# Differential attention on eight cores: halo queries by head pairs, own queries first, transposes instead of folding products

## The chip, the cores and the metric

The kernel runs as one program on the 8 cores of one Trainium2 chip. Each core computes the output for its own 256 tokens; there is no exchange between cores. The metric is the device time in microseconds of the slowest core. TensorE is called PE in the profile, VectorE DVE, ScalarE ACT, GpSimd POOL, SyncE SP.

## The reference, cut to what matters

Two layers over x of 2048 x 1024 float32. The change is in layer 0, in its differential attention:

```python
s = einsum('bqhcd,bkhcd->bhcqk', q, k) * Dh ** -0.5      # 4 heads, c = 2 parts of 64
mask = key_chunk[None, :] <= q_chunk[:, None]            # chunks of 64 tokens
p = softmax(where(mask, s, -inf))
a = p[:, :, 0] - lam * p[:, :, 1]
o = einsum('bhqk,bkhd->bqhd', a, v)                      # v is 128 wide per head
```

Each head has two softmaxes over the same keys, and their difference weighs v. Beside it layer 0 has a multi-scale pooling. The two together are gated and go through an output projection with RMS norms. Layer 1 is a sliding-window attention over 128 keys. So a core needs layer 0's result for its own 256 tokens and for the 64 before them, the halo.

## The kernel before, in words

**Stages.** `input_projection` computes keys and values of all 2048 tokens and queries, pooling inputs and gates of the core's 320 (64 halo + 256 own), and stores queries, keys, values and gates to DRAM. `attention_and_pooling` reads them back. `layer0_output` is the output projection of layer 0, `layer1` the rest. Each stage gives every engine its instructions in a fixed order; semaphores join them.

**Units.** Attention works through units of 128 query rows. `units` (L932) lists them head by head: `"halo"`, 0, 1. Kinds 0 and 1 are the two blocks of 128 own queries. Such a unit has two parts, one for each softmax; a part has four chunks of up to 512 keys, and each chunk takes two score products, with the high and the low half of the queries (L1230, L1234), into one of four score banks. The last chunk also gets a mask product (L1233). A halo unit has one part (`parts`, L942): its 128 rows are the head's 64 halo queries for softmax 0 and again for softmax 1, and four products per chunk (L1224 to L1227) with zero-padded queries fill both halves. So 80 score chunks are made in all, in 12 units.

**One unit through the engines.** VectorE takes the negated maximum of each span of a chunk (`maxima`, L1132). ScalarE takes the exponentials with their sums (L1069) and frees the bank. VectorE works out the shifts between spans (L1142 to L1147) and, one unit later, the weights (L1156 to L1166). GpSimd multiplies the second part by its weights (L1042); for own units it also scales and joins the last chunk (L1048, L1053). VectorE joins the other three chunks (`join`, L1173). A halo unit is not joined: GpSimd scales its only part, and TensorE's fold products (L1253) turn each tile of 128 x 128 and add its two halves in one step, against `c.fold`, two 64-wide identities above each other. Own units are turned by plain transposes (L1255). ScalarE copies the turned weights to `wt` (L1082). The halo columns of `wt` stand left of the own ones for even heads, right for odd heads.

**Order.** TensorE's loop (L1287 on) has one pass per unit u: in each of four steps it turns a chunk of unit u - 2, scores the next chunk (one chunk ahead), and at the steps in `values_at` multiplies two tiles of 128 keys with V (`values`, L1258). A head's values run from the pass two after its last unit. The last head's remaining tiles follow behind the loop (L1299). VectorE's pass u: maxima of u, weights of u - 1 after the first chunk, shifts of u, joins of u - 1 (L1177 to L1187). ScalarE's pass (L1099): factors of u - 1, exponentials of u, copies of u - 2; an own unit's exponentials wait for the joins of the unit two before where that was an own unit too.

**Loads.** SyncE's queue runs through the projection's steps and issues the loads for attention near its end (L492 to L525): keys of heads 0 and 1 (`load_keys`, in halves), at L511 the halo queries of heads 0 and 1, the own queries of head 0, the second half of the keys of head 1, then own queries of head 1 and the halo queries of heads 2 and 3, and values. The first score waits for both halo and own queries of head 0 (L1209). In attention, keys and values of heads 2 and 3 are loaded when the buffers come free (L1016 to L1022).

**Behind attention.** ScalarE and VectorE split the first four output weights and the pooled part of y (L1117 to L1123, L1192 to L1201), with which TensorE starts the output projection (L1548 to L1550) before the norms of the heads (L1573). The wait for these early weights is at L1555.

Of the kernel before, what the change touches and what calls it, by code (L numbers as in the profile page):

```python
# [27 lines left out]
P = 128  # L28
# [87 lines left out]
def load_halo_queries(sp, c, d, pair):  # L116

    heads = slice(2 * pair, 2 * pair + 2)
# [38 lines left out]
def input_projection(nc, c, a, d):  # L157
# [89 lines left out]
    with ExitStack() as ctx:  # L247
# [128 lines left out]
        def run_sync(sp):  # L376
# [32 lines left out]
            def store_query(i):  # L409
# [4 lines left out]
                for m in range(2):  # L414
                    rows = slice(m * HD, (m + 1) * HD)
                    sp.dma_start(d["q_hi"][:, g, m], hi[rows, HALO:QN]).then_inc(rounded_stored[r % ROUNDS], 16)
                    sp.dma_start(d["halo_hi"][:, g, m, m * HALO:(m + 1) * HALO], hi[rows, 0:HALO]
                                 ).then_inc(rounded_stored[r % ROUNDS], 16)
                sp.wait_ge(rest_ready, r + 1)
                for m in range(2):  # L420
                    rows = slice(m * HD, (m + 1) * HD)
                    sp.dma_start(d["q_lo"][:, g, m], lo[rows, HALO:QN]).then_inc(stored[i % STAGES], 16)
                    sp.dma_start(d["halo_lo"][:, g, m, m * HALO:(m + 1) * HALO], lo[rows, 0:HALO]
# [34 lines left out]
            for i in range(STEPS0):  # L458
# [10 lines left out]
                if i == 9:  # L469
# [11 lines left out]
                    for name in ("halo_hi", "halo_lo"):  # L481
                        sp.dma_start(d[name].rearrange("p h m q -> p h (m q)")[:, :, HALO:3 * HALO],
                                     c.mask_all[HD:P].bitcast(F32).unsqueeze(1).to_broadcast([HD, HEADS, P])).then_inc(loaded, 16)
# [218 lines left out]
        def run_vector(dve):  # L702
# [48 lines left out]
            def lambdas():  # L751
# [7 lines left out]
                dve.tensor_copy(c.fold[0:HD, :], c.ident[0:HD, 0:HD])  # L759
                dve.tensor_copy(c.fold[HD:P, :], c.ident[HD:P, HD:P])  # L760
# [5 lines left out]
                dve.memset(c.lam_halo[0:HD, :], 1.0)  # L766
                dve.wait_ge(lam_exped, 1)
                dve.scalar_tensor_tensor(c.lam[:, 1:2], lam_exp[:, 1:2], LAMBDA_INIT, lam_exp[:, 0:1],
                                         ALU.subtract, ALU.subtract)
                dve.scalar_tensor_tensor(c.lam_halo[HD:P, :], lam_exp[HD:P, 1:2], LAMBDA_INIT, lam_exp[HD:P, 0:1],  # L770
# [146 lines left out]
def attention_and_pooling(nc, c, a, d):  # L917
# [12 lines left out]
    kinds = ("halo", 0, 1)  # L930
    PER = len(kinds)
    units = [(h, kind) for h in range(HEADS) for kind in kinds]  # L932
    UNITS = len(units)
# [8 lines left out]
    def parts(u):  # L942

        return 1 if units[u][1] == "halo" else 2
# [14 lines left out]
    def weight_columns(u):  # L959

        h, kind = units[u]
        if kind == "halo":
            return slice(0, HALO) if h % 2 == 0 else slice(QN, QN + HALO)
        return slice(HALO + kind * P, HALO + (kind + 1) * P)
# [3 lines left out]

    score_base = [NCH * sum(parts(v) for v in range(u)) for u in range(UNITS + 1)]
    mains = [u for u in range(UNITS) if parts(u) == 2]  # L970
    with ExitStack() as ctx:
# [27 lines left out]
        y = first[(UNITS - 3) % 3][:, 0:EARLY * QN].rearrange("p (g t) -> p g t", t=QN)  # L999
        s_bank, t_bank, o_bank = c.bank[0:4], c.bank[4:6], c.bank[6:8]  # L1000

        def probs(u, m):
            return first[u % 3] if m == 0 else second[u % 2]

        def t_view(u, n):
            at, keys = chunk(u, n)
            q = weight_columns(u)
            cols = q.stop - q.start
            return t_bank[n % 2][:, 0:keys // P * cols].rearrange("p (k n) -> p k n", n=cols)

        def run_sync(sp):
# [4 lines left out]
            for g in range(2, HEADS):  # L1016

                sp.wait_ge(scores, score_base[PER * (g - 1)])
# [1258 lines left out]
```

## Time and profile before

| | us |
|---|---|
| median of three runs | 557.57 (557.41 to 561.29) |
| the profiled execution | 559.67 |
| its span on core 5, the slowest | 557.9 |
| spans of cores 0 to 7 | 556.7, 548.5, 549.7, 553.7, 550.4, 557.9, 547.9, 552.4 |
| mean granted TensorE clock, cores 0 to 7 | 0.967, 0.971, 0.972, 0.968, 0.972, 0.967, 0.972, 0.968 |

The profile is of one execution. Its rows are of core 5, with times from the start of that core's span; 1.8 us of the execution lie around the span. A clock of 1.00 is 2.4 GHz. An instruction's duration on TensorE includes time in which the next one already runs, so differences between starts are the better cost. Attention lasts from 269.4 to 395 us.

### The profile page before, as it was taken

To read this page: it belongs to the slowest core of one execution; us is meant where nothing else is said; L and a number is where in the kernel's file an instruction comes from. 1 tells how busy PE (TensorE), PEld (TensorE's weight loads), DVE (VectorE), ACT (ScalarE), POOL (GpSimd) and SP (SyncE) were. 2 spreads that over 40 slices of the span, in tenths; PEclk is the share of its full clock that TensorE was granted. 3 is DMA by queue.
4 is the path that set the end of the run, shared out by engine and by line. 5 is a ranking of instruction groups with operands and counts; after the bars stand their busy time and mean duration, and the time that the engine had idled before them with its cause. 6 is when DMAs were issued, how large, how long until landed. Compare 5 with 4: busy or idle time off the path is not lost.

```text
span 557.9 us, 8384 instructions; the slowest of 8 cores (547.9 to 557.9 us)
## 1 busy us (share of the span) xinstructions
PE 504.5 (90%) x2992; PEld 441.5 (79%) x2992; DVE 354.1 (63%) x674; ACT 284.6 (51%) x674; POOL 173.5 (31%) x204
## 2 busy tenths in 40 slices
PE   2989999999999999999698999997988799897995
PEld 2988889998989899989576868675775699896874
DVE  3698156384758683511398776765446699878663
ACT  4744354334253445221488677776526545676642
POOL 0536104042323241310046353535011046742001
PEclk9989999999999999999798999998999979899899
DMA  7858886256655742569999054200961257833132
GB/s 225 243 189 234 233 248 237 70 181 190 204 166 188 217 148 72 137 152 196 257 212 263 15 135 93 76 14 34 283 219 40 76 153 206 224 122 113 43 110 75
DMA packets 51675, 87.77 MB, mean 157 GB/s; under 512 B 7794, under 2 KB 30450, under 8 KB 51634
## 3 DMA queue, kind: packets, MB, share of 16 engines
q1 hardware_dynamic: 51634, 87.24, 55.5%
q8 instruction: 24, 0.39, 0.3%
q14 instruction: 17, 0.14, 0.1%
HBM read 68.28 MB, written 16.52 MB: 152 GB/s over the span
## 4 chain that ended last, share of the span: by engine, by line
PE 59%; DVE 17%; DMA 7%; ACT 6%; issue 4%; POOL 3%; SPq 3%; ACTq 0%; DVEq 0%; POOLq 0%
PE bank L903 30%; PE bank L1274 5%; PE bank L1230 3%; DMA in_w_raw<-in_w_in 3%; DMA stock<-q_lo 2%; PE bank L1234 2%; DVE stock L1876 2%; PE bank L1253 2%; DVE heads L1889 2%; DVE da_neg_max L1132 2%; PE bank L1548 1%; PE bank L1255 1%; PE bank L1550 1%; PE bank L1549 1%; DVE da_first L1173 1%
## 5 line engine op out<-in xcount | busy, mean ns | idle before, releaser
L690 POOL TENSOR_TENSOR in_stage<-in_direct,in_rotated 128x256 f32<-128x256 f32 (+1 forms) x36 | 33.6, 934 | 143.4 <-DVE in_rotated L788 112.4
L903 PE MATMUL bank<-in_hn_lo,stock 128*128 128x256 f32 x256 | 72.7, 284 | 0.0
L602 ACT ACTIVATE in_rounded<-in_stage 128x256 fp32r<-128x256 f32 (+1 forms) x36 | 15.2, 422 | 103.2 <-POOL in_stage L690 91.8
L1132 DVE TENSOR_REDUCE da_neg_max<-bank 128x1 f32<-128x512 f32 (+1 forms) x96 | 50.9, 573 | 26.4 <-PE bank L1227 15.5
L903 PE MATMUL bank<-in_hn_hi,stock 128*128 128x256 f32 x256 | 49.0, 289 | 2.3 <-DVE in_u L724 2.3
L903 PE MATMUL bank<-stock,in_hn_lo 128*128 128x512 f32 x128 | 50.6, 396 | 0.0
L1069 ACT ACTIVATE da_first<-bank,da_neg_max 128x512 f32<-128x512 f32 (+2 forms) x56 | 34.3, 620 | 29.2 <-DVE da_neg_max L1132 29.1
L903 PEld LDWEIGHTS bank<-in_hn_lo,stock 128*128 128x128 f32 x256 | 48.9, 191 | 0.1
L903 PE MATMUL bank<-second_home,stock 128*128 128x256 f32 x256 | 47.6, 282 | 0.5 <-issue 0.5
L106 PE MATMUL bank<-hn_hi,stock 128*128 128x256 f32 (+1 forms) x144 | 44.7, 310 | 1.9 <-DVE hn_lo L1506 1.6
L108 PE MATMUL bank<-hn_hi,stock 128*128 128x256 f32 (+1 forms) x144 | 43.7, 304 | 0.0
L107 PE MATMUL bank<-hn_lo,stock 128*128 128x256 f32 (+1 forms) x144 | 43.7, 303 | 0.0
L903 PEld LDWEIGHTS bank<-in_hn_hi,stock 128*128 128x128 f32 x256 | 41.1, 194 | 2.6 <-DVE stock L531 2.5
L903 PE MATMUL bank<-stock,in_hn_hi 128*128 128x512 f32 x128 | 40.2, 395 | 1.0 <-DVE stock L531 1.0
L903 PEld LDWEIGHTS bank<-second_home,stock 128*128 128x128 f32 x256 | 40.1, 188 | 0.7 <-issue 0.6
L903 PE MATMUL bank<-in_hn_hi,in_w_hi 128*128 128x320 f32 (+1 forms) x96 | 31.1, 324 | 10.3 <-DVE in_hn_lo L709 10.3
L903 PE MATMUL bank<-stock,second_home 128*128 128x512 f32 x128 | 39.9, 393 | 0.0
L1042 POOL TENSOR_SCALAR da_second<-da_second,da_weight 128x512 f32<-128x512 f32 (+2 forms) x40 | 25.6, 661 | 43.7 <-DVE da_weight L1164 43.7
L531 DVE TENSOR_TENSOR in_w_lo<-in_w_raw,in_w_hi 128x1024 fp32r<-128x1024 f32 (+1 forms) x13 | 14.9, 1143 | 30.5 <-ACT in_w_hi L543 30.4
L106 PEld LDWEIGHTS bank<-hn_hi,stock 128*128 128x128 f32 x144 | 30.2, 210 | 3.2 <-issue 1.7
L1230 PE MATMUL bank<-stock 128*128 128x512 f32 (+1 forms) x64 | 29.4, 460 | 3.6 <-ACT da_first L1069 3.6
L696 POOL TENSOR_TENSOR in_stage<-in_stage,in_rounded 128x256 fp32r<-128x256 f32 (+1 forms) x36 | 30.8, 863 | 2.7 <-ACT in_rounded L602 2.7
(260 smaller groups left out, 1414.8 us busy)
## 6 DMA issues: line engine op xcount, KB each, us to landing
in_w_raw<-in_w_in SPq DMA_DIRECT2D x23, 512.0 KB, 5.5
raw<-in_w_in SPq DMA_DIRECT2D x18, 512.0 KB, 4.5
stock<-k SPq DMA_DIRECT2D x32, 256.0 KB, 9.6
in_xt<-in_xt SPq DMA_DIRECT2D x28, 256.0 KB, 4.5
in_x_rows<-in_x_rows SPq DMA_DIRECT2D x12, 512.0 KB, 6.1
k<-in_rounded SPq DMA_DIRECT2D x32, 128.0 KB, 4.0
k<-in_stage SPq DMA_DIRECT2D x32, 128.0 KB, 4.1
v<-in_stage SPq DMA_DIRECT2D x16, 256.0 KB, 5.0
```

The source lines that it names most:

```text
L106: pe.matmul(bank, c.w_hi[:, r, cols], c.hn1_hi[:, k, tok], start=(k == 0), stop=False)
L107: pe.matmul(bank, c.w_hi[:, r, cols], c.hn1_lo[:, k, tok], start=False, stop=False)
L108: last = pe.matmul(bank, c.w_lo[:, r, cols], c.hn1_hi[:, k, tok], start=False, stop=(k == KT - 1))
L602: act.activation(rounded[r % ROUNDS][:, 0:n], stage[i % STAGES][:, 0:n].bitcast(F32), ACT.Copy).then_inc(rounded_ready, 1)
L690: pool.tensor_tensor(stage[i % STAGES][:, 0:n].bitcast(F32), direct[r % 2][:, 0:n], rotated[r % 2][:, 0:n], ALU.add).then_inc(roped, 1)
L696: pool.tensor_tensor(whole, whole.bitcast(F32), rounded[r % ROUNDS][:, 0:n].bitcast(F32), ALU.subtract).then_inc(rest_ready, 1)
L903: mm = pe.matmul(bank, still, moving, start=(k == 0 and n_pass == 0), stop=(k == KT - 1 and n_pass == 2))
L1042: last = pool.tensor_scalar(block_of, block_of, weight[u % 2][:, m, span:span + 1], 1.0, ALU.mult, ALU.mult)
L1069: e = act.activation(probs(u, m)[:, at:at + keys], s_bank[s % 4][:, inside:inside + keys], ACT.Exp, bias=neg_max[u % 2][:, m, span:span + ...
L1132: top = dve.tensor_reduce(neg_max[u % 2][:, m, span:span + 1], s_bank[s % 4][:, inside:inside + keys], AX.X, ALU.max, negate=True)
L1230: pe.matmul(bank, q_hi[:, 2 * h + m, q], k_stack[r][:, m, at:at + keys], start=True, stop=False)
L1274: mm = pe.matmul(o_bank[h % 2][:, seen.start - cols.start:seen.stop - cols.start], v[h % 2][:, k], wt[:, k, seen], start=(k == 0), stop=(k ...
```

## The change

- Two heads' halo queries share one unit: 64 rows of head a, 64 of head a + 1, with two parts like every other unit. There are 10 units: for each pair (a, 0), (a, 1), (a, "halo"), (a + 1, 0), (a + 1, 1). The chunk's eight products use the padded queries of head a against its keys and those of head a + 1 against its own, into the same bank. DRAM and SBUF hold the halo queries as [head a | zeros | head a + 1].
- Halo units are joined like the others and turned by plain transposes, 28 in all. `c.fold`, `lam_halo` and the one-part cases go. `wt` gets both heads' halo columns by one copy.
- Loads: own queries of head 0, then the second half of the keys of head 1, then halo queries of pair 0; halo queries of pair 1 behind the own queries of head 3. The first unit waits for the own queries only. Keys of heads 2 and 3 are asked for after the third and fifth unit, ahead of both loads of values.
- Values run in six runs of 3, 3, 3, 3, 2 and 2 tiles, from the step after the first turned chunk of a head's last unit; for the last head they stand between the turns of its last unit and behind them.

```diff
-            sp.dma_start(halo[half * HD:(half + 1) * HD, heads].rearrange("p h m q -> p (h m q)").bitcast(F32),
-                         d[name][:, heads].rearrange("p h m q -> p (h m q)")).then_inc(c.q_loaded[2 * pair], 16)
+            sp.dma_start(halo[half * HD:(half + 1) * HD, pair].rearrange("p m q -> p (m q)").bitcast(F32),
+                         d[name][:, pair].rearrange("p m q -> p (m q)")).then_inc(c.q_loaded[2 * pair + 1], 16)
...
-                    load_halo_queries(sp, c, d, 0)
                     load_queries(sp, c, d, 0)
                     load_keys(sp, c, d, 1, 1)
+                    load_halo_queries(sp, c, d, 0)
                 if i == first_tail + 2:
                     load_queries(sp, c, d, 1)
-                    load_halo_queries(sp, c, d, 1)
...
                     load_queries(sp, c, d, 3)
+                    load_halo_queries(sp, c, d, 1)
...
-    units = [(h, kind) for h in range(HEADS) for kind in kinds]
-    UNITS = len(units)
+    units = [unit for a in range(0, HEADS, 2) for unit in ((a, 0), (a, 1), (a, "halo"), (a + 1, 0), (a + 1, 1))]
+    UNITS, PARTS = len(units), 2
...
-    TURNED, LAG, TOGETHER = PER + 1, PER + 3, 2
-    values_at = {(PER * h + TURNED + n // NCH, n % NCH): (h, TOGETHER * (n - NCH + 1))
-                 for h in range(HEADS) for n in range(NCH - 1, NCH - 1 + TILES // TOGETHER)}
+    last_unit = [units.index((h, "halo") if h % 2 == 0 else (h, 1)) for h in range(HEADS)]
+    TURNED, LAG = 2, 3
+    RUNS = (3, 3, 3, 3, 2, 2)
+    values_at = {(last_unit[h] + TURNED + (n + 1) // NCH, (n + 1) % NCH): (h, sum(RUNS[:n]), sum(RUNS[:n + 1]))
+                 for h in range(HEADS) for n in range(len(RUNS))}
...
-                sp.wait_ge(scores, score_base[PER * (g - 1)])
+                sp.wait_ge(scores, score_base[last_unit[g - 2] + 1])
                 for half in range(KEY_HALVES):
                     load_keys(sp, c, d, g, half)
+            for g in range(2, HEADS):
                 sp.wait_ge(output, g - 1)
                 load_values(sp, c, d, g)
...
-                if n == 0 and u >= 2 and parts(u) == 2 and parts(u - 2) == 2:
-
-                    act.wait_ge(joined, (NCH - 1) * (mains.index(u - 2) + 1))
-                    act.wait_ge(last_joined, mains.index(u - 2) + 1)
+                if n == 0 and u >= 2:
+
+                    act.wait_ge(joined, (NCH - 1) * (u - 1))
+                    act.wait_ge(last_joined, u - 1)
...
-                        pe.matmul(bank, halo_hi[:, h, 0], k_stack[r][:, 0, at:at + keys], start=True, stop=False)
-                        pe.matmul(bank, halo_lo[:, h, 0], k_stack[r][:, 0, at:at + keys], start=False, stop=False)
-                        pe.matmul(bank, halo_hi[:, h, 1], k_stack[r][:, 1, at:at + keys], start=False, stop=False)
-                        mm = pe.matmul(bank, halo_lo[:, h, 1], k_stack[r][:, 1, at:at + keys], start=False, stop=True)
+                        for r in range(2):
+                            pe.matmul(bank, halo_hi[:, h // 2, m, r * HALO:r * HALO + P], k_stack[r][:, m, at:at + keys], start=(r == 0), stop=False)
+                            mm = pe.matmul(bank, halo_lo[:, h // 2, m, r * HALO:r * HALO + P], k_stack[r][:, m, at:at + keys], start=False, stop=(r == 1))
...
-                    if parts(u) == 1:
-                        tr = pe.matmul(t_bank[n % 2][:, k * HALO:(k + 1) * HALO], tile, c.fold[:], start=True, stop=True)
-                    else:
-                        tr = pe.transpose(t_bank[n % 2][:, k * P:(k + 1) * P], tile, c.ident[:])
+                    tr = pe.transpose(t_bank[n % 2][:, k * P:(k + 1) * P], tile, c.ident[:])
...
-            for k in range(TOGETHER, TILES, TOGETHER):
-                values(HEADS - 1, k)
+            for n in range(NCH):
+                if (UNITS + 2, n) in values_at:
+                    values(*values_at[UNITS + 2, n])
```

## Rows read from the trace of the kernel before

**Rows 1.** The page, busy time, share of the span and instructions of each engine.

```profile
PE 504.5 (90%) x2992; PEld 441.5 (79%) x2992; DVE 354.1 (63%) x674; ACT 284.6 (51%) x674; POOL 173.5 (31%) x204
```

**Rows 2.** Stretches of attention: length, busy us (instructions) by engine, clock, DMA share, GB/s.

```profile
263.00:269.40 6.40, 1.16 (x9) 0.89 (x7) 0.49 (x1) 1.75 (x2) 0.00 (x0) 0.92 0.95 172
269.40:276.50 7.10, 7.10 (x21) 5.81 (x22) 2.87 (x7) 2.43 (x7) 0.00 (x0) 0.59 1.03 273
282.40:292.70 10.30, 9.73 (x58) 8.00 (x58) 9.24 (x25) 9.00 (x34) 4.63 (x8) 1.00 0.91 229
...
307.40:319.80 12.40, 12.40 (x67) 10.08 (x66) 8.54 (x24) 8.85 (x31) 4.62 (x8) 1.00 0.04 8
...
335.10:363.20 28.10, 27.13 (x144) 21.03 (x144) 20.33 (x58) 20.61 (x66) 12.21 (x20) 1.00 0.35 82
```

**Rows 3.** Groups by line with their forms, attention: busy us, mean ns, idle before.

```profile
L1132 DVE TENSOR_REDUCE da_neg_max<-bank 128x1 f32<-128x512 f32 x60 | 38.7, 683 | 16.7 <-PE bank L1227 12.3 <-PE bank L1234 4.3
...
L1253 PE MATMUL bank<-fold,da_first 128*128 128x64 f32 x112 | 14.2, 267 | 0.0
```

**Rows 4.** Timeline of TensorE, attention: start us, us, instruction and count.

```profile
311.36 1.00 PE L1253 MATMUL bank<-fold,da_first 128*128 128x64 f32 x8
312.17 0.47 PE L1230 MATMUL bank<-stock 128*128 128x512 f32 x1
...
318.73 1.24 PE L1274 MATMUL bank<-da_wt,stock 128*128 128x320 f32 x4
319.80 0.60 PE L1255 MATMUL bank<-ident,da_first 128*128 128x128 f32 x4
320.16 0.47 PE L1224 MATMUL bank<-stock 128*128 128x512 f32 x1
...
321.17 1.24 PE L1274 MATMUL bank<-da_wt,stock 128*128 128x320 f32 x4
...
325.04 0.36 PE L1224 MATMUL bank<-stock 128*128 128x256 f32 x1
...
325.59 0.82 PE L1274 MATMUL bank<-da_wt,stock 128*128 128x256 f32 x4
```

**Rows 5.** Chain of waits at the end of a halo pass: start us, us, work.

```profile
325.79 0.43 DVE da_neg_max L1132
...
330.64 0.50 PE bank L1230
```

**Rows 6.** Timelines of VectorE, then GpSimd, in attention and at its end.

```profile
327.02 2.07 DVE L1173 SCALAR_TENSOR_TENSOR da_first<-da_first,da_weight,da_second 128x512 f32<-128x512 f32 x3
...
321.50 2.93 POOL L1042 TENSOR_SCALAR da_second<-da_second,da_weight 128x512 f32<-128x512 f32 x5 [6.78 <-DVE da_weight L1164]
...
377.21 5.54 POOL L1042 TENSOR_SCALAR da_second<-da_second,da_weight 128x512 f32<-128x512 f32 x5 [5.52 <-DVE da_weight L1164]
...
377.93 3.15 DVE L1173 SCALAR_TENSOR_TENSOR da_first<-da_first,da_weight,da_second 128x512 f32<-128x512 f32 x3 [0.83 <-POOL da_second L1042]
```

**Rows 7.** Timelines around the first score: SyncE's DMA issues, then TensorE.

```profile
251.27 1.10 SPq L121 DMA_DIRECT2D stock<-halo_hi  x2
...
254.91 1.21 SPq L129 DMA_DIRECT2D stock<-q_lo  x2
...
269.38 0.80 PE L1224 MATMUL bank<-stock 128*128 128x512 f32 x1 [5.24 <-DMA stock<-q_lo]
```

**Rows 8.** End of attention: TensorE, then VectorE and ScalarE.

```profile
372.28 0.47 PE L1234 MATMUL bank<-stock 128*128 128x512 f32 x1
...
385.14 1.08 PE L1255 MATMUL bank<-ident,da_first 128*128 128x128 f32 x4 [1.86 <-POOL da_first L1053]
386.02 9.28 PE L1274 MATMUL bank<-da_wt,second_home 128*128 128x320 f32 x32
...
391.59 2.35 DVE L1197 TENSOR_TENSOR stock<-raw,stock 128x1024 fp32r<-128x1024 f32 x2
...
386.76 1.99 ACT L1119 ACTIVATE stock<-raw 128x1024 fp32r<-128x1024 f32 x2
```

More of the change, by code:

```diff
@@ L957, in n_spans, with weight_tiles @@
         return NCH if units[u][1] == "halo" else NCH + 1
[L959 to L964, printed above, removed]
+    def weight_tiles(wt, u, tiles):
+        if units[u][1] == "halo":
+            return wt[:, tiles].rearrange("p k (b t) -> p k b t", t=HALO)[:, :, 0:6:5]
+        at = HALO + units[u][1] * P
+        return wt[:, tiles, at:at + P].rearrange("p k (b t) -> p k b t", t=HALO)
     def head_columns(h):
         return slice(0, QN) if h % 2 == 0 else slice(HALO, HALO + QN)
-    score_base = [NCH * sum(parts(v) for v in range(u)) for u in range(UNITS + 1)]
-    mains = [u for u in range(UNITS) if parts(u) == 2]
+    score_base = [NCH * PARTS * u for u in range(UNITS + 1)]
     with ExitStack() as ctx:
@@ L1126, in maxima @@
             def maxima(u, n):
-                for m in range(parts(u)):
-                    s = score_base[u] + parts(u) * n + m
+                for m in range(PARTS):
+                    s = score_base[u] + PARTS * n + m
                     dve.wait_ge(scores, s + 1)
@@ L1150, in weights @@
             def weights(u):
[L1152 removed]
+                r, ns, k = u % 2, n_spans(u), PARTS
                 dve.wait_ge(exped, score_base[u + 1])
@@ L1168, in join @@
             def join(u, n):
-                if parts(u) == 2:
-                    dve.wait_ge(scaled, NCH * u + n + 1)
-                    for span, at, keys in spans(u, n):
-                        to, other = probs(u, 0)[:, at:at + keys], probs(u, 1)[:, at:at + keys]
-                        both = dve.scalar_tensor_tensor(to, to, weight[u % 2][:, 0, span:span + 1], other, ALU.mult, ALU.add)
-                    both.then_inc(joined, 1)
+                dve.wait_ge(scaled, NCH * u + n + 1)
+                for span, at, keys in spans(u, n):
+                    to, other = probs(u, 0)[:, at:at + keys], probs(u, 1)[:, at:at + keys]
+                    both = dve.scalar_tensor_tensor(to, to, weight[u % 2][:, 0, span:span + 1], other, ALU.mult, ALU.add)
+                both.then_inc(joined, 1)
             for u in range(UNITS + 1):
@@ L1205, in score @@
                 h, kind = units[u]
-                r = h % 2
                 at, keys = chunk(u, n)
-                if n == 0 and kind == "halo":
-                    pe.wait_ge(q_loaded[h // 2 * 2], 128)
-                if n == 0 and kind == 0:
-                    pe.wait_ge(q_loaded[h], 64)
-                if kind == "halo" and n % 2 == 0:
-                    pe.wait_ge(k_loaded[r][n // 2], 64 * (h // 2 + 1))
-                for m in range(parts(u)):
-                    s = score_base[u] + parts(u) * n + m
+                if n == 0:
+                    if kind == 0:
+                        pe.wait_ge(q_loaded[h], 64)
+                    elif kind == "halo":
+                        pe.wait_ge(q_loaded[h + 1], 128)
+                if n % 2 == 0 and (kind == "halo" or kind == 0 and h % 2 == 0):
+                    pe.wait_ge(k_loaded[kind == "halo"][n // 2], 64 * (h // 2 + 1))
+                for m in range(PARTS):
+                    s = score_base[u] + PARTS * n + m
                     if s < 4:
@@ L1266, in values @@
                         pe.wait_ge(taken, h - 1)
-                pe.wait_ge(copied, NCH * (PER * h + PER - 1) + first_tile * P // BANK + 1)
+                pe.wait_ge(copied, NCH * last_unit[h] + (end - 1) * P // BANK + 1)
                 cols = head_columns(h)
-                for k in range(first_tile, first_tile + TOGETHER):
+                for k in range(first_tile, end):
                     seen = cols
@@ L2118, in build @@
         c.bank = [ctx.enter_context(nc.psum_tensor(f"bank{i}", [P, BANK], F32)) for i in range(8)]
-        c.ident, c.ones, c.eps, c.fold = sb("ident", [P, P]), sb("ones", [P, P]), sb("eps", [P, 1]), sb("fold", [P, HALO])
-        c.lam, c.lam_halo, c.subln, c.lower = sb("lam", [P, 2]), sb("lam_halo", [P, 1]), sb("subln", [P, 1]), sb("lower", [P, 1])
+        c.ident, c.ones, c.eps = sb("ident", [P, P]), sb("ones", [P, P]), sb("eps", [P, 1])
+        c.lam, c.subln, c.lower = sb("lam", [P, 2]), sb("subln", [P, 1]), sb("lower", [P, 1])
         c.pool_scale, c.sinks = sb("pool_scale", [P, len(WINDOWS)]), sb("sinks", [P, HEADS1])
```

84 lines of the change are left out of this document (33 added, 51 removed).

## The prediction

> **What bounds the kernel now.** The page comes first: TensorE is busy 90% of the span, VectorE 63%, ScalarE 51% and GpSimd 31% [rows 1]. The share over the span decides nothing about one stage, so the second view is the busy time by stretch, cut at the passes of the attention loop [rows 2]. The reader is to see two kinds of passes there. Where products with V run (307.4 to 319.8) TensorE is busy all of 12.40 us and VectorE 8.54. Where none run (282.4 to 292.7) VectorE is busy 9.24 of 10.30 us. A head (three passes, 335.1 to 363.2) costs 28.1 us with TensorE busy 27.13, but busy time is made of overlapping durations.
>
> The third view, TensorE's timeline, gives real costs as differences of starts [rows 4]: values of two tiles 1.07 us (318.73 to 319.80), four plain transposes 0.36 (319.80 to 320.16), eight folding products 0.81 (311.36 to 312.17), four score products of 512 keys 1.01 (320.16 to 321.17), four of 256 keys 0.55 (325.04 to 325.59); for a chunk's two masks I add 0.2. Work per head: scores 4.2 + 3.95 + 3.6, transposes 31 x 0.09 = 2.8, folding 28 x 0.10 = 2.8, values 8.15 (14 tiles at 0.54, the narrow last two 0.66); sum 25.5. The other 2.6 us of 28.1 are seen in the fourth view, the chain of waits [rows 5]: the last maximum of a halo pass starts at 325.79, then come shifts, three joins (2.07 us, [rows 6]), the next maxima and exponentials, and TensorE resumes at 330.64. These 5.2 us from the end of the last score (325.59) hold 3.8 us of other TensorE work, so 1.4 are idle. Four score banks are half a unit, so TensorE cannot run further ahead.
>
> The profiled execution took 559.67 us (span 557.9, 1.8 around it); the median of the runs shown is 557.57, 2.1 lower. A gain worked out below is taken from both.
>
> **The change, part by part.**
>
> *Folding.* 112 instructions (56 tiles, two instructions each; 14.2 us busy, [rows 3]) become 28 transposes. Eight instructions are four tiles, so 14 groups at 0.81 are 11.3 us; seven groups of four transposes at 0.36 are 2.5. TensorE loses 8.8 us of work, 2.2 per head. Work per pair of heads falls from 51.0 to 46.6 us.
>
> *Scores.* Halo scores are 64 products before (4 heads x 4 chunks x 4) and 64 after (2 pairs x 4 chunks x 2 parts x 4): no change. A halo unit now scores 7.2 us instead of 3.6, with maxima and exponentials in 8 chunks: 80 chunks in all, as before.
>
> *VectorE.* Two halo units now join: 6 joins at 0.69, +4.1 us. Two units fewer need shifts (0.8 us, 326.2 to 327.02) and weights; with 0.8 to 1.1 us for those that is -3.4. So about +0.7 over the stage. A reduction of 512 costs 38.7 / 60 = 0.645 us [rows 3]. Every unit now costs VectorE 4.6 to 5.4 (maxima) + 0.7 (shifts) + 1.1 (weights) + 2.07 (joins): 9.2 us for an own unit, 8.5 for a halo unit.
>
> *ScalarE, GpSimd, constants.* 16 copies of at most 256 columns become 8 of at most 512: less work on an engine that is busy 8.85 of 12.40 us [rows 2], and on no end of a chain: nothing. GpSimd goes from 16 to 12 operations for the halos, nothing. The fold table and lam_halo (four small VectorE instructions in the projection, beside TensorE at work): nothing; with no cover it would be under 1 us. Stores of halo queries keep their count; the two fills halve: nothing. The two loads of keys and values are reordered, keys of pair two first. They are asked for after the third and fifth unit and needed at the sixth and at the eighth, over 15 us later: nothing; a late one would cost at most the 5.2 us that the start waits.
>
> *The start.* SyncE issues four halo loads of 128 KB (251.27 to 253.6), then the four query loads, the last at 254.91 + 0.6. TensorE has been free since 264.1 and waits 5.24 us for them [rows 7]. After the change own queries come first, halo loads behind them and behind the second half of the keys of head 1. 512 KB leave the head of the queue; at the 172 GB/s of that stretch [rows 2] this is 3.0 us. Bounds: 0 (all transfers share the engines and the last lands when it did) and 5.2 (the whole wait). I take 3.0.
>
> *The passes.* I walk from end of scores to end of scores, each pass the larger of TensorE's work and VectorE's. Passes after: 0: 6.2 (as the halo pass before, 269.4 to 275.6 at the 0.59 clock [rows 2]; an own unit has the same 16 products). 1: 6.9, no joins yet. 2: 9.0. 3, 4, 6, 8, 9: 9.2 each, VectorE's; TensorE's work in them is 5.6 to 7.7. 5: 11.5 = scores 4.1 + transposes 1.5 + 11 tiles 5.9. 7: 14.5 = halo scores 7.2 + 1.4 + 5.9. Sum 94.1. The same walk over the three passes of a head of before gives 10.2 (scores 4.2, three foldings and a turn 2.8, six tiles 3.2) + 9.3 (3.6, 1.45, eight tiles 4.3) + 7.7 (3.95, 1.5, the last tiles 0.66, idle 1.6) = 27.2 where the row has 28.1: 0.3 lost per pass. With nine such, 2.9, the sum is 97.0. Before, first score to last is 269.38 to 372.75 [rows 7, 8]: 103.4. Gain 6.4. Bounds: no loss per pass, 9.3. The other end takes whole measured passes of VectorE: 10.3 us for one without values [rows 2] (9.6 for the halo's), 12.4 less 1.5 of folding and plus or minus half a us for tiles for one with values, plus 2.7 in the halo's; so 7.5 + 10.3 + 9.6 + 10.3 + 11.4 + 10.4 + 11.4 + 13.1 + 10.3 + 11.4 = 105.7, where before had 106.8 to the end of the same joins (376.2): gain 1.1. I take 6.4, since the walk closes on three passes of before within 4%.
>
> *The end.* Six tiles of head 3's values now run before the turn that waits for GpSimd's join (385.14, [rows 8]), where TensorE idles 1.86 + 1.58 us: the 32 products from 386.02 on, 9.0 us, shrink by 12, about 3.3 us. But the next work needs the early output weights, whose VectorE part ends at 391.59 + 2.35 = 393.94, behind ScalarE's copies that follow its last weight copy (386.76, [rows 8]). That chain does not move, or moves 0.3 us later, since the last turn now stands behind two runs of values. So TensorE waits from about 391.8 to 394.2: gain 0.9. Bounds 0 and 3.3.
>
> Sum: 3.0 + 6.4 + 0.9 = 10.3 us. Behind attention everything is a chain from its end, so this passes on: 559.7 - 10.3 = 549.4 for an execution like the profiled one, 547.3 against the median.
>
> **Rivals.**
>
> *R1, whole passes.* Engines with nearly equal loads don't overlap as a sum of maxima; each pass costs what its kind cost. For it: the pass without values took 10.30 us where VectorE's sum is 9.2 [rows 2]. Against: DMA was dense there (0.91), and the walk closes in mid-stage. Gain 3.0 + 1.1 + 0.9 = 5.0: 552.6.
>
> *R2, the start gives nothing.* The queues are full (0.95 of DMA time at 172 GB/s, [rows 2]), and with keys, values and gates under way the queries land with the rest. 550.3.
>
> *R3, slower.* Every unit now has joins on VectorE and a whole chain on GpSimd, and ScalarE's exponentials of each unit wait for the join of the unit two before. At the end of attention the two ran side by side: five multiplications took 5.54 us where 2.93 is the row alone, three joins 3.15 where 2.07 is, and the first join waited 0.83 for GpSimd [rows 6]. If the even passes push them together like this, a border costs VectorE 1.08 + 0.83 = 1.9 us more; nine of them are 17.2 and the time is 564.5. It decides from 10.3 / 9 = 1.1 us a border. Against: in mid-stage GpSimd begins about 1.7 us after the joins before it and takes 5.1 (321.50 to 326.7, [rows 6]), so it ends near 6.9, and in a pass of 9.2 the next joins start near 7.1.
>
> The Trainium skill (SBUF — State Buffer, "SBUF: two separate sides") states that VectorE with two inputs from SBUF and GpSimd take turns on a shared port pair as an exclusive lock. The rows agree: 2.93 + 2.07 = 5.0 in turn, 5.54 measured side by side. By that rule R3 costs only what overlaps, and in my walk the two miss each other by 0.2 us.
>
> **How the numbers follow.** Forecast 0.55 at 547.3; R2 0.15 at 550.3; R1 0.20 at 552.6; R3 0.07 at 564.5; 0.03 for what I don't name. All lower bounds of gain together give 1.1 us (556.5), all upper ones 17.8 (539.8). The range of eight in ten is 541 to 556. A measurement tells about 1% (5.6 us) from no change: faster needs under 552.0. The forecast gives 0.52, R2 0.11 and R1 0.08 to faster, 0.71; slower takes R3's 0.07; the same 0.22.
>
> **What would show it.** Right: the first score 2 to 4 us earlier on the slowest core; first to last score near 97 us; no two-pass transposes; the pass of the second halo the longest, near 14 us; passes without values near 9.2 with VectorE over 90% busy; TensorE waiting about 2 us for the early weights. R1 shows as passes of 10 us or more and TensorE idle in them behind maxima; R2 as the same wait for q_lo; R3 as joins over 0.9 us each in mid-stage. The forecast is wrong if the stretch from first to last score is over 101 us, or if the gain of attention is not seen at the first product of the second layer.

## The result, and the profile after

The changed kernel took 552.70 us (median of 4 runs) against 558.60 of the kernel before: ratio 0.9875, 95% interval 0.9829 to 0.992. On another chip (e11 below) the ratio was 0.9907 (0.9873 to 0.9941). So it is about 1% faster, inside the stated range of 541 to 556, and at 552.70 just above the 552.0 from which I called it faster by over 1%; the forecast of 547.3 was 5.4 us too low. Cores 4 to 7 ran at a lower clock in one of the four runs (573.56 us, left out of the ratio) and in every run of e0, e5 and e7, so of those three only cores 0 to 3 are read and no ratio is given.

The profiled execution took 552.40 us; its slowest core is core 3, not 5. The page of that core, busy time, share and instructions of each engine, against [rows 1]:

```profile
PE 495.9 (90%) x2908; PEld 428.3 (78%) x2908; DVE 356.9 (65%) x668; ACT 283.3 (51%) x664; POOL 168.1 (31%) x200
```

84 TensorE instructions are gone (112 less 28), and 8.6 us of its busy time (7.6 between the medians of the cores). VectorE has 2.8 us more. What is missing is seen only by stage. The table is worked out from starts of instructions in the trace, as medians over the eight cores: from one of TensorE's last projection products to the first score (0.4 to 0.5 there means that TensorE did not wait); from there to the last score product; to the first early product of the output projection; to the first product for the norms of the heads; to the first product of layer 1; to the end. The last two rows are the same two kernels on the third chip (e8 and e11 below).

| us | wait | scores | to early product | to norms | to layer 1 | to the end | span |
|---|---|---|---|---|---|---|---|
| before | 1.7 | 100.5 | 23.4 | 2.8 | 38.8 | 121.3 | 551.4 |
| changed | 0.5 | 93.1 | 24.8 | 4.4 | 40.3 | 122.0 | 548.0 |
| before, e8 | 1.4 | 100.1 | 24.2 | 2.8 | 40.3 | 119.5 | 550.2 |
| changed, e11 | 0.5 | 93.0 | 24.0 | 4.4 | 40.3 | 120.4 | 545.8 |

The scores gained 7.4 us (9.9 on core 5), 1.2 came at the start, and behind the last score 1.4 + 1.6 + 1.5 + 0.7 went back. In the second pair the scores gained 7.1 and the start 0.9; behind the last score only the 1.6 before the norms and 0.9 of the end went back. So the gain in the scores, the loss before the norms and that of the end stand in both pairs; the losses of 1.4 and 1.5 do not. The one of the end was not looked into.

The passes of the loop, core 3, in stretches (length, busy us of TensorE, its weight loads, VectorE, ScalarE, GpSimd, then clock, DMA share, GB/s), against [rows 2]; the last three rows are from the end of attention and the output projection:

```profile
286.50:295.90 9.40, 8.13 (x39) 5.42 (x40) 9.25 (x23) 7.11 (x22) 5.04 (x8) 1.00 0.96 287
...
306.10:317.10 11.00, 11.00 (x58) 8.77 (x57) 8.13 (x23) 8.10 (x26) 5.11 (x8) 1.00 1.03 217
327.10:340.90 13.80, 13.80 (x72) 11.06 (x71) 8.13 (x22) 8.76 (x26) 5.13 (x8) 1.00 0.00 0
340.90:349.10 8.20, 7.32 (x40) 5.16 (x39) 8.03 (x24) 6.39 (x20) 3.41 (x6) 1.00 0.47 128
369.30:372.90 3.60, 3.54 (x11) 2.51 (x12) 0.00 (x0) 0.40 (x1) 0.95 (x1) 0.60 0.00 0
...
383.20:387.60 4.40, 4.35 (x12) 3.49 (x13) 1.23 (x1) 0.40 (x1) 0.00 (x0) 0.61 0.86 229
400.90:404.30 3.40, 3.40 (x9) 2.62 (x9) 1.23 (x2) 0.00 (x0) 0.00 (x0) 0.52 0.25 40
```

The first four rows are passes 3, 5, 7 and 8 of the walk, cut about 1 us behind the ends of their scores. The first and fourth are passes without values: 9.4 and 8.2 us, VectorE busy 9.25 and 8.03. The second (11.0) and third (13.8, the second halo) are filled by TensorE. The two kinds of passes are where the walk put them. In the last three rows TensorE's granted clock is 0.60, 0.61 and 0.52: part of each stretch at 1.2 GHz. The kernel before has such a stretch at the end of attention too. On core 5, before, during and after its last turn:

```profile
379.00:384.50 5.50, 2.56 (x19) 1.82 (x17) 3.48 (x4) 4.25 (x7) 5.42 (x6) 1.00 0.00 0
384.50:388.00 3.50, 2.86 (x8) 2.24 (x9) 0.09 (x1) 1.74 (x3) 0.50 (x1) 0.52 0.00 0
388.00:395.10 7.10, 7.10 (x30) 5.12 (x28) 5.94 (x5) 3.80 (x4) 0.00 (x0) 1.00 0.58 160
```

TensorE's timeline at the end of attention, core 3 (start us, us, instruction; the time in brackets is idle time before it), against [rows 8]:

```profile
369.36 2.89 PE L1252 MATMUL bank<-da_wt,second_home 128*128 128x320 f32 x6 [1.67 <-ACT da_wt L1068]
372.04 1.06 PE L1233 MATMUL bank<-ident,da_first 128*128 128x128 f32 x4
372.90 2.05 PE L1252 MATMUL bank<-da_wt,second_home 128*128 128x320 f32 x6
374.79 0.60 PE L1233 MATMUL bank<-ident,da_first 128*128 128x128 f32 x4
375.22 5.12 PE L1252 MATMUL bank<-da_wt,second_home 128*128 128x320 f32 x20
383.25 0.47 PE L1527 MATMUL bank<-stock,hn_hi 128*128 128x512 f32 x1 [2.90 <-DVE stock L1181]
...
387.65 0.70 PE L1552 MATMUL bank<-out_rms,ones 128*128 128x320 f32 x2
```

GpSimd's last join there, on the same core, ended at 370.26:

```profile
368.99 1.27 POOL L1039 TENSOR_TENSOR da_first<-da_first,da_second 128x512 f32<-128x512 f32 x1
```

Before, the last turn followed the join by 0.1 us (385.14 behind 385.0). Now it starts at 374.79, 4.5 us behind it: the first three tiles of values wait for a weight copy, then take 2.7 us (372.04 - 369.36) where 1.6 is the price at full clock (TensorE runs at 1.2 GHz for part of them). Then the values end near 380.3, and TensorE idles 2.90 us for VectorE's part of the early weights. ScalarE shows the chain:

```profile
367.32 1.28 ACT L1100 ACT_TABLE_LOAD   x1
368.62 1.08 ACT L1068 ACTIVATE da_wt<-bank 128x512 f32<-128x512 f32 x2
373.14 0.60 ACT L1068 ACTIVATE da_wt<-bank 128x512 f32<-128x512 f32 x1 [3.44 <-PE bank L1233]
375.42 0.60 ACT L1068 ACTIVATE da_wt<-bank 128x512 f32<-128x512 f32 x1 [1.69 <-PE bank L1233]
375.92 2.00 ACT L1105 ACTIVATE stock<-raw 128x1024 fp32r<-128x1024 f32 x2
377.81 1.26 ACT L1108 ACTIVATE hn_hi<-da_first 128x1280 fp32r<-128x1280 f32 x1
378.97 1.99 ACT L1105 ACTIVATE stock<-raw 128x1024 fp32r<-128x1024 f32 x2
```

The table load (1.28 us) stands in front of the copies on which the first values wait, ScalarE then idles 3.44 us, and its copies of early weights start only behind the last copy of turned weights. VectorE's last part ends at 383.1.

### The profile page after: what moved, and what is told of

It is laid out like the page before. It is cut to its first block, busy times and chain, and to the rows that moved or that the text cites. A ratio compares the mean times of both kernels' runs of the same rounds, so it can differ in the third digit from the quotient of the medians.

```text
span 550.6 us, 8187 instructions; the slowest of 8 cores (543.7 to 550.6 us)
## 1 busy us (share of the span) xinstructions
PE 495.9 (90%) x2908; PEld 428.3 (78%) x2908; DVE 356.9 (65%) x668; ACT 283.3 (51%) x664; POOL 168.1 (31%) x200
## 4 chain that ended last, share of the span: by engine, by line
PE 60%; DVE 21%; ACT 7%; DMA 5%; issue 3%; POOL 1%; SPq 1%; DVEq 0%; ACTq 0%
PE bank L897 34%; PE bank L1252 5%; DMA in_w_raw<-in_w_in 3%; DVE da_neg_max L1118 3%; DVE heads L1868 2%; DVE stock L1855 2%; DMA stock<-q_lo 2%; PE bank L1233 2%; PE bank L1527 2%; PE bank L1528 2%; PE bank L1529 2%; PE bank L1214 2%; DVE in_hn_lo L708 1%; DVE da_first L1157 1%; PE bank L1218 1%
## 5 line engine op out<-in xcount | busy, mean ns | idle before, releaser
L689 POOL TENSOR_TENSOR in_stage<-in_direct,in_rotated 128x256 f32<-128x256 f32 (+1 forms) x36 | 33.6, 932 | 141.8 <-DVE in_rotated L782 103.4
L1029 POOL TENSOR_SCALAR da_second<-da_second,da_weight 128x512 f32<-128x512 f32 (+2 forms) x48 | 30.6, 657 | 80.5 <-DVE da_weight L1149 80.5
L1055 ACT ACTIVATE da_first<-bank,da_neg_max 128x512 f32<-128x512 f32 (+2 forms) x48 | 29.0, 610 | 15.4 <-DVE da_neg_max L1118 13.5
```

The costliest lines, as they stand in the source:

```text
L689: pool.tensor_tensor(stage[i % STAGES][:, 0:n].bitcast(F32), direct[r % 2][:, 0:n], rotated[r % 2][:, 0:n], ALU.add).then_inc(roped, 1)
L1029: last = pool.tensor_scalar(block_of, block_of, weight[u % 2][:, 1, span:span + 1], 1.0, ALU.mult, ALU.mult)
L1055: e = act.activation(probs(u, m)[:, at:at + keys], s_bank[s % 4][:, inside:inside + keys], ACT.Exp, bias=neg_max[u % 2][:, m, span:span + ...
```

## The experiments

Times are medians; a ratio is to the kernel before on the same chip, with its interval.

**e1_values_behind**, the last head's values all behind the last turn:

```diff
-                    if (u, n) in values_at:
+                    if (u, n) in values_at and values_at[u, n][0] < HEADS - 1:
                         values(*values_at[u, n])
-            for n in range(NCH):
-                if (UNITS + 2, n) in values_at:
-                    values(*values_at[UNITS + 2, n])
+            for n in range(len(RUNS)):
+                values(HEADS - 1, sum(RUNS[:n]), sum(RUNS[:n + 1]))
```

> The changed kernel with one part undone: none of the last head's products with V stand between the turns of its last unit, all sixteen tiles come behind them. Theory A (the six tiles in front hold up the last turn, and with it ScalarE's and VectorE's chain to the early output weights): the last turn starts when GpSimd's join ends, some 4 us earlier after the last score than in the changed kernel (17.3 us there on core 3), TensorE no longer idles 2.9 us before the first early product, the stretch from last score to the first norm product falls from 28 to 30 us to 26 us, and the time is 3 to 5 us under the changed kernel (ratio to before 0.979 to 0.983). Theory B (the work only changes its place, TensorE needs 9 us for the tiles anyway): the norm products start within 1 us of where they did, ratio 0.986 to 0.989.

Ratio 0.9862 (0.9816 to 0.9908), which is theory B's; the interval is wide, and by the time alone e1 can't be told from the changed kernel. The median core is steadier: 540.8 to 543.0 us in the four runs that the ratio rests on, 546.0 to 549.2 in those of the changed kernel. By stage it can: last score to early product 22.8 us (24.8), to norms 2.9 (4.4), to layer 1 38.8 (40.3), median span 540.8 (548.0). TensorE's timeline, core 3:

```profile
370.67 0.63 PE L1233 MATMUL bank<-ident,da_first 128*128 128x128 f32 x4 [0.49 <-POOL da_first L1039]
371.13 10.05 PE L1252 MATMUL bank<-da_wt,second_home 128*128 128x320 f32 x32
380.93 0.48 PE L1526 MATMUL bank<-stock,hn_hi 128*128 128x512 f32 x1
```

The last turn follows GpSimd's join again, and the early products follow the values at once. Theory A holds for the place and for 3.6 us up to the norms (25.6 us behind the last score, 29.3 in the changed kernel); the time of the slowest core does not confirm it. The 1.5 us behind the norms go with the clock: on cores 2 and 6 the way to layer 1 took 42.0 us at a granted clock of 0.92, on the other six 38.8 at 1.00.

**e4_splits_early**, values left between the turns, ScalarE's work moved. `split(n)`, a new helper, holds ScalarE's copy of one early weight, and for n = 1 that of the early y; the loop that did this behind attention is gone:

```diff
...
+                    if (u, n) == (UNITS + 1, 1):
+                        act.wait_ge(scores, score_base[UNITS])
+                        split(0)
+                        split(1)
...
-                if u == UNITS:
-
-                    act.preload_act_table_set("natural_log_exp_and_others")
...
+            split(2)
+            split(3)
+            act.preload_act_table_set("natural_log_exp_and_others")
```

> The changed kernel with ScalarE's work at the end moved: two of the four copies of early output weights and the copy of y go in front of the last two copies of turned weights, where ScalarE idles 3.4 us, and the table load goes behind all of them. The values stay between the turns. Theory A (the end is set by ScalarE's and VectorE's chain behind the last turn): TensorE's first early product follows the last value product with under 0.5 us of idling (2.9 in the changed kernel), the norm products start 3 us earlier or more, time 3 to 6 us under the changed kernel, ratio 0.977 to 0.983. Theory B (values at a lower clock and the last turn set it): under 1 us earlier, ratio 0.986 to 0.989.

544.02 us, ratio 0.9764 (0.9736 to 0.9793), faster than both kernels and a little more than theory A foretold. Last score to early product 19.5 us on every core, to norms 2.8. TensorE's timeline and then ScalarE's, core 3:

```profile
366.95 1.85 PE L1255 MATMUL bank<-da_wt,second_home 128*128 128x320 f32 x6 [0.25 <-ACT da_wt L1068]
368.64 0.60 PE L1236 MATMUL bank<-ident,da_first 128*128 128x128 f32 x4
369.07 1.78 PE L1255 MATMUL bank<-da_wt,second_home 128*128 128x320 f32 x6
370.69 0.60 PE L1236 MATMUL bank<-ident,da_first 128*128 128x128 f32 x4
371.13 5.12 PE L1255 MATMUL bank<-da_wt,second_home 128*128 128x320 f32 x20
376.01 0.48 PE L1530 MATMUL bank<-stock,hn_hi 128*128 128x512 f32 x1
```

```profile
366.20 1.13 ACT L1068 ACTIVATE da_wt<-bank 128x512 f32<-128x512 f32 x2
367.23 1.99 ACT L1086 ACTIVATE stock<-raw 128x1024 fp32r<-128x1024 f32 x2
369.12 1.26 ACT L1089 ACTIVATE hn_hi<-da_first 128x1280 fp32r<-128x1280 f32 x1
370.28 0.59 ACT L1068 ACTIVATE da_wt<-bank 128x512 f32<-128x512 f32 x1
371.33 0.60 ACT L1068 ACTIVATE da_wt<-bank 128x512 f32<-128x512 f32 x1 [0.46 <-PE bank L1236]
371.82 1.99 ACT L1086 ACTIVATE stock<-raw 128x1024 fp32r<-128x1024 f32 x2
373.83 1.28 ACT L1111 ACT_TABLE_LOAD   x1
```

TensorE waits 0.25 us at the first values, not 1.67, and never for early weights; its clock is 1.00 from the last score to the first early product on all eight cores, and the three tiles take 1.7 us. Theory A. Both halves of the edit act here: the table load leaves the way of the first values, the weights come early. Their shares were not run apart.

**e10_splits_early_again** and **e11_after_third**, the same kernel and the changed one side by side on a third chip.

> The kernel with the early weights moved, once more, beside the changed kernel on one chip: ratio to before 0.974 to 0.980, first early product 19.5 us after the last score.

> The changed kernel beside it: ratio to before 0.985 to 0.992, first early product 24 to 26 us after the last score.

Ratios 0.9739 (0.9715 to 0.9763; 0.974 was the edge of the forecast) and 0.9907 (0.9873 to 0.9941), 543.47 and 552.37 us; early product 19.5 and 24.0 us behind the last score. Of the 8.9 us between them, 4.6 are in that stage and 1.5 in the norms. To layer 1 both take 40.3, and from there to the end e10 takes 1.1 more in the profiled execution, so the rest is not located.

**e2_halo_loads_first**, the load order undone alone:

```diff
+                    load_halo_queries(sp, c, d, 0)
                     load_queries(sp, c, d, 0)
                     load_keys(sp, c, d, 1, 1)
-                    load_halo_queries(sp, c, d, 0)
```

> The changed kernel with one part undone: the four loads of halo queries are issued ahead of the own queries of head 0 again, while the first unit still waits for own queries only. Theory A (bytes at the head of the queue hold up the own queries): the first score starts 1 to 3 us later over the cores than in the changed kernel (there at 259.9 to 265.9 us), and the time rises by 1 to 3 us, ratio 0.990 to 0.993. Theory B (the transfers share the engines, so order does not count, and the slow start of core 5 before was one core's bad luck): first scores as in the changed kernel within 0.5 us on the median of the cores, ratio within 0.002 of 0.9875.

Ratio 0.9906 (0.9875 to 0.9938). First scores at 258.6 to 266.2 us, the changed kernel's range; they follow the last projection product by 0.5 us on the median, by 3.2 and 2.5 on two cores. So the order alone is worth nothing on the median, as theory B had it. The ratio falls into theory A's range, but its interval holds both, and the changed kernel itself has 0.9907 in e11.

**e9_start_undone**, order and wait undone:

```diff
...
-                        pe.wait_ge(q_loaded[h], 64)
-                    elif kind == "halo":
-                        pe.wait_ge(q_loaded[h + 1], 128)
+                        pe.wait_ge(q_loaded[h], 128 if h % 2 == 0 else 64)
```

> The changed kernel with the whole start undone: the halo loads come first and the first unit waits for them and for the own queries, as before. Theory A (what the first unit waits for sets its start; the extra wait is what was removed, not the bytes in front): on most cores the first score starts 1 to 3 us after TensorE's last projection product, where it is 0.4 to 0.5 on most cores of the changed kernel, and 0.5 to 2.7 us are added to the time. Theory B (the wait of the kernel before was one execution's luck): 0.4 to 0.6 us on at least six of eight cores.

**e8_before_again**, the kernel before, run once beside e9, e10 and e11.

> The kernel before once more, for its waits at the first score. Theory A: the first score starts over 1 us after the last projection product on at least five of eight cores again, over 3 us on one or two. Theory B: 0.4 to 0.6 us on most cores.

| first score after the last projection product, us | median | cores over 1 | longest |
|---|---|---|---|
| before, e8 | 1.7, 1.4 | 6, 5 | 5.9, 4.5 |
| e9 | 1.2 | 4 | 3.4 |
| e2 | 0.5 | 2 | 3.2 |
| changed, e11 | 0.5, 0.5 | 3, 2 | 2.7, 1.4 |

In e9 four cores of eight have no wait, so the condition of neither theory was met; theory A has it by tendency: five or six cores wait over 1 us before, four in e9, two or three where the first unit waits for own queries only. With one or two executions of each this is a count and no proof, and it is under what a time can show: e9 has 0.9913 (0.9884 to 0.9942) and e11 0.9907. The forecast of e8 held (five cores over 1 us, two over 3).

**e3_two_pass_turns**, halo tiles turned by full products:

```diff
-                    tr = pe.transpose(t_bank[n % 2][:, k * P:(k + 1) * P], tile, c.ident[:])
+                    if units[u][1] == "halo":
+                        tr = pe.matmul(t_bank[n % 2][:, k * P:(k + 1) * P], tile, c.ident[:], start=True, stop=True)
...
```

> The changed kernel with the 28 plain transposes of the halo units replaced by full products against the identity, 56 instructions where transposes are 28; same result. Theory A (VectorE sets the pace of the passes in which halo units are turned, the fifth and the tenth): the product turns cost TensorE about 0.1 to 0.2 us a tile but it is hidden, first to last score stays at 92 to 93 us, ratio within 0.002 of 0.9875. Theory B (TensorE's work sets the pace everywhere, so what the folding gave back was its 8.8 us): 28 tiles at 0.1 to 0.2 us are 3 to 5 us more from first to last score, ratio 0.993 to 0.996.

Ratio 0.9926 (0.9903 to 0.9948). TensorE's timeline, core 1, a step with product turns and one with transposes:

```profile
304.29 1.05 PE L1234 MATMUL bank<-ident,da_first 128*128 128x128 f32 x8
305.10 0.48 PE L1214 MATMUL bank<-stock 128*128 128x512 f32 x1
...
307.94 0.61 PE L1234 MATMUL bank<-ident,da_first 128*128 128x128 f32 x4
308.31 0.48 PE L1214 MATMUL bank<-stock 128*128 128x512 f32 x1
```

Eight products take 0.81 us, four transposes 0.37, so 28 tiles add 3.1 us of work; first to last score grew by 1.1 us (94.2 against 93.1). About a third shows, so theory A's "hidden" is wrong by 1.1 us and theory B's 3 to 5 is too much. It shows in the two passes that turn a halo unit, 4 and 9 of the walk's count, and a little in pass 5: from end of scores to end of scores 10.38, 10.06 and 11.47 us on core 1, where the changed kernel has 9.93, 9.61 and 11.21 on the same core.

**e5_own_first_fold**, the kernel before with own units first, the changed loads and the six runs:

```diff
...
-    kinds = ("halo", 0, 1)
+    kinds = (0, 1, "halo")
...
+    RUNS = (3, 3, 3, 3, 2, 2)
...
```

> The kernel before with two parts of the change alone: own queries of each head first (units 0, 1, halo), loads in the changed order, and the six runs of values; halo units stay one per head, with one part, folded by products. Theory A (pairing the halos is what shortens the passes: a short halo pass follows each pair of own units and leaves VectorE and TensorE waiting in turn, and TensorE still has 8.8 us of folding): first to last score 98 to 101 us against 100.5 before and 93 after. Theory B (the order and the runs of values do it): 93 to 96 us. The end is like the changed kernel's or shorter, as the last unit is a halo unit without a join.

**e0_after_again**, the changed kernel beside it.

> The changed kernel once more, so that the parts are read beside it on one chip. Ratio to before 0.985 to 0.992, first to last score 93 us, first early product 24 to 26 us after the last score.

Cores 0 to 3, medians: first to last score 107.9 us in e5, 93.0 in e0; last score to early product 19.9 and 24.0. In e5 the last score is a halo unit's, scored while joins of an own unit are still to be turned, so the sum of the two stages is what compares: 127.8, against 117.0 in e0 and 123.9 in the kernel before. The spans of these cores over all runs on this chip say the same: 551.4 us before, 558.1 in e5, 548.0 in e0. Own units first are no gain by themselves, they cost 4 us and more; the pairing of the halos, with the folding that goes with it, is worth about 11. Theory B is out. Theory A has the direction, but its 98 to 101 us were 7 too low; why this order costs so much was not run apart.

**e7_two_joins**, e4's kernel with one join of three moved from VectorE to GpSimd in nine units:

```diff
+        def by_vector(u):
+            return NCH - 2 if u < UNITS - 1 else NCH - 1
...
-                for span, at, keys in spans(u, NCH - 1):
+                for n in range(by_vector(u), NCH):
+                    for span, at, keys in spans(u, n):
...
-                    for n in range(NCH - 1):
+                    for n in range(by_vector(u - 1)):
                         join(u - 1, n)
```

> The kernel with the early weights moved (ratio 0.976), and in nine of ten units the third join goes from VectorE to GpSimd, which now scales and adds two chunks. Theory A (VectorE sets the pace of the passes with few or no values, six of ten): each such pass loses 0.69 us of VectorE's work, first to last score falls from 93 to 89 or 90 us, ratio 0.969 to 0.973. Theory B (the border is a chain of maximum, shift, join and exponential that TensorE waits out, or GpSimd's 2 us more come late and hold up the turn of the third chunk, or the two engines slow each other as at the end, where five multiplications took 5.54 us and not 2.93): 93 us or more, ratio 0.976 or above.

Cores 0 to 3: first to last score 95.6 us, 2.6 more than e0. Nine joins of 0.69 us, six us, have left VectorE, and yet it is busy 91.9 us between 255 and 368 on core 1, in e0 87.7. Theory B. VectorE's and GpSimd's timelines, core 1, at one border:

```profile
326.64 1.23 DVE L1139 TENSOR_TENSOR da_visible_max<-da_neg_max,hidden 128x10 f32<-128x10 f32 x1
327.90 0.16 DVE L1142 TENSOR_REDUCE da_least<-da_visible_max 128x2 f32<-128x10 f32 x1
328.10 0.17 DVE L1144 TENSOR_TENSOR da_shift<-da_least,da_visible_max 128x10 f32<-128x10 f32 x1
328.19 1.41 DVE L1168 SCALAR_TENSOR_TENSOR da_first<-da_first,da_weight,da_second 128x512 f32<-128x512 f32 x2
```

```profile
325.76 2.08 POOL L1047 TENSOR_TENSOR da_first<-da_first,da_second 128x896 f32<-128x896 f32 x1
```

GpSimd's addition of 896 columns runs to 327.84. VectorE's first shift operation, of ten columns, starts at 326.64 and takes 1.23 us, to 327.87, where 0.17 is its time alone. It ends when GpSimd's does. On this core one of the two shift operations is held so at six of ten borders (1.23 to 1.67 us), and at two more it is a join, 2.61 and 2.87 us for 0.75. TensorE waits 6.3 us in all for VectorE's joins between 255 and 365 us, in e0 2.0.

## Why the prediction was right or wrong, point by point

- *Folding.* The size was right as far as it can be read: 7.6 us of TensorE's busy time gone on the median core, for 8.8 of work by differences of starts. Busy time is made of overlapping durations and grows at the lower clock, so it is no exact test. How much of it shows was not measured by itself; e3 says about a third of a change in halo turns does.
- *The passes.* Right in kind: an own pass without values is VectorE's, and the second halo's is the longest. The sum was too careful: 93.1 where 97.0 was foretold. From end of scores to end of scores, core 3, passes 4, 6 and 9 took 9.9, 9.8 and 9.6 for 9.2, so the loss between the engines, put at 0.3 a pass, is there, and larger in these. But pass 0 took 4.3 us (5.4 on cores that did not wait at the start) for 6.2, as it ran at full clock, pass 1 took 6.4 for 6.9, and pass 8 took 7.8 for 9.2; passes 2, 3, 5 and 7 came within 0.3. The term that was mis-sized is the 2.9 us for waits, and passes 0, 1 and 8 beside it; that the misses partly cancel in the walk's sum of 94.1 is luck. Why pass 8 is so short is not shown. And 103.4 us of before were core 5's alone, with its first 16 products at half clock; the median core had 100.5. So the gain was 7.4 on the median, 9.9 on core 5, foretold 6.4.
- *The start.* The foretold sign came: on the slowest core the first score is at 265.5 us for 269.4 (263.5 for 266.7 from e8 to e11). The cause did not. The 3.0 us were 512 KB over a bandwidth; e2 shows that the bytes in front don't count on the median. What seems to count is that the first unit no longer waits for halo loads, and that is 1.2 us on the median core; e9 supports it by a count of cores only. R2 (nothing) is nearer for the median core. But the metric is the slowest core, and the cores with the longest waits were the slowest ones: core 5 before (5.9 us), core 1 in e8 (4.5). What the start gives in the metric is not shown.
- *The end* is the step that failed. The text said that the chain to the early weights "does not move, or moves 0.3 us later", and gained 0.9. The last turn moved 4.5 us behind GpSimd's join, since six tiles stand before it on TensorE's queue, the first of them behind ScalarE's table load. With the norms the stage lost 3.0 us, 1.4 from e8 to e11. TensorE's clock hides most of the difference between the two pairs. From last score to early product each kernel has two values, by the granted clock of that stage:

| last score to early product, us | clock 0.86 | 0.92 to 0.93 | 0.99 to 1.00 |
|---|---|---|---|
| before and e8 | 23.6 to 24.4 | 22.8 to 23.1 | none |
| changed and e11 | none | 25.7 | 24.0 |
| e1 | none | 22.6 to 23.1 | 21.5 |
| e4 and e10 | none | none | 19.5 |

At equal clock the changed kernel is 2.6 to 2.9 us longer here, which fits the 2.90 us that TensorE idles; a better clock in this stage hides part of it. Then the early products run at 0.61 and push the norms 1.6 later, which the kernel before (2.8 to 2.9 on all sixteen cores) does not have. e1 and e4 take both back.
- *Behind attention.* "This passes on" fails in the table by 1.5 us before layer 1, but that the change did it is not shown. The stretch takes 38.8 us on cores where its clock is 1.00, 40.3 at 0.96 and 42.0 at 0.92. Before, three cores of eight have 40.3, in e8 six, in the changed kernel seven and in e11 all eight. What decides it is not the length of TensorE's pauses: it waits 1.8 us for the heads' y and 2.3 later, the same on both cores of these rows of the kernel before, 5 and 3:

```profile
397.90:436.70 38.80, 34.73 (x158) 25.15 (x156) 22.75 (x22) 18.28 (x37) 5.39 (x3) 1.00 0.52 170
394.10:434.40 40.30, 36.24 (x157) 25.84 (x155) 22.73 (x22) 18.24 (x37) 5.36 (x3) 0.96 0.50 158
```

- *The rivals.* R1's whole passes did not come: passes 3 and 8 took 9.1 and 7.8 where it has 10.3, passes 4, 6 and 9 took 9.6 to 9.9 where it has 11.4. R3's mechanism is there in the changed kernel, but small: the 30 joins took 21.8 us, 0.73 each, and of the shift operations two were held to 0.67 and 1.14 us and three to 0.31 to 0.45. e7 shows its price when GpSimd's addition is 1.1 to 1.6 us longer and falls on VectorE's shifts.
- Start 1.2 for 3.0, scores 7.4 for 6.4, end -3.0 for 0.9 (with the norms), behind -2.2 for 0: 3.4 for 10.3 on the median span (551.4 to 548.0). The forecast was for the slowest core, and that gained more, 5.9 us by the medians of the runs: it was 6.5 us behind the median core before (557.9 to 551.4) and 2.6 after (550.6 to 548.0). The part that I walked pass by pass came out 1.0 too low; the losses sit in the stages that I had left as they were. The time lies inside the range because the range was wide, not because these terms were right.

## What to carry to other kernels

Before work is put in front of a waiting instruction on an in-order queue, follow what hangs on that instruction: here six tiles "for free" in front of the last turn delayed a ScalarE-VectorE chain by more than they saved, and the first of them waited behind a table load (its own share was not run). Where such a chain has idle time ahead of it, move the chain's independent part (here weight copies) there; that gave ratios of 0.9764 and 0.9739 where the changed kernel has 0.9875 and 0.9907: 1.1 and 1.7% more, beside the 1.25 and 0.9 that the change itself brought. Take waits from all cores before you call them the kernel's, and keep apart what a change does to the median core and to the slowest. Where a stage has two or three values among the cores, compare them at equal granted clock.

## What the runs showed of the hardware that I had not expected

VectorE's operations on tiny tensors are held too while GpSimd works: 1.23 us for ten columns in e7, and 0.47 for four in the kernel before (326.25, ending as GpSimd's join of 325.42 + 1.28 did), 0.17 otherwise. In the changed kernel, core 3, it is 1.14 for eight columns, VectorE's row and then GpSimd's:

```profile
287.16 1.14 DVE L1133 TENSOR_TENSOR da_shift<-da_least,da_visible_max 128x8 f32<-128x8 f32 x1
287.00 1.28 POOL L1039 TENSOR_TENSOR da_first<-da_first,da_second 128x512 f32<-128x512 f32 x1
```

The Trainium skill (SBUF — State Buffer, "SBUF: two separate sides") calls the shared port an exclusive lock held for a whole instruction, and these rows agree: VectorE's operation ends with GpSimd's, whatever its own size.

TensorE's clock fell to half after idle stretches of 1.7, 2.9 and 1.8 us at the end of attention and in the output projection of the changed kernel, core 3 (granted 0.60, 0.61, 0.52), and stayed at 1.00 in e4 at the end of attention, where TensorE had no such pause. The length of a pause alone does not decide it: the kernel before has the same two pauses of 1.8 and 2.3 us in the output projection on cores 5 and 3, and the clock of the stretch is 1.00 on the one and 0.96 on the other.
